# Ten slots instead of eight in the feed-forward weight ring, and the first normalisation's beta moved to TensorE

## The diff under test

The ring of the feed-forward stage gets 10 slots, five double ones. The fourth additional split buffer (`wHmore3`, `wLmore3`) leaves the place of the new slots; its low part now takes the place of `u2f`, so VectorE waits for the last reader of `u2f` before its first use. Beta of the first normalisation is no longer spread and copied: `skip` adds it by matmuls of a selecting matrix, scaled by ALPHA on ScalarE, with the rows of beta, straight into the final sum. Gamma is still spread, in 4 pieces, and VectorE multiplies by it in four steps `x1`; GpSimd has no work left. The later pieces and the rows of the second gate come four pieces earlier in the plan.

```diff
--- before.py
+++ after.py
@@ -52,7 +52,7 @@
 PITCH = SLOT + 192
 HALF = SLOT // 2
 RING = 5
-MORE = 3
+MORE = 5
 W_RING = 4
 W_MORE = 4
 AHEAD = 6
@@ -82,7 +82,7 @@
     return units + [("dn", j, part, n) for part, n in ((0, 6), (6, 2)) for j in (PAIRS - 2, PAIRS - 1)]
 
 
-LN_PIECES = 12
+LN_PIECES = 8
 HALVES = [(what, i, start + n) for what, i, start, count in weight_units() for n in range(count)]
 FIRST_HALF = {(what, i): h for h, (what, i, part) in reversed(list(enumerate(HALVES)))}
 PART_HALF = {half: h for h, half in enumerate(HALVES)}
@@ -263,7 +263,9 @@
         start = FIRST_HALF["dn", n // 2] + 4 * (n % 2)
         at(start, ("lnrow", n))
         at(start + 3, ("lnrow_e", n))
-    at(FIRST_HALF["dn", 6], ("x1_move", 0))
+    for q in range(4):
+        at(FIRST_HALF["dn", 2 + q // 2] + 2 + 4 * (q % 2), ("x1", q))
+    at(FIRST_HALF["dn", 5], ("x1_move", 0))
     for n in range(2):
         start, i = FIRST_HALF["dn", LN_PIECES // 2 + n], 4 + 2 * n
         at(start, ("diag", i), ("diag", i + 1))
@@ -477,8 +479,8 @@
     g1row = over("g1row", [Q, D], F32, 128)
     res = over("res", [Q, D], F32, 32)
     nrm = over("nrm", [Q, D], F32, 40)
-    lnrow = over("lnrow", [4, D], F32, 88)
-    ln1r = over("ln1r", [OWN, 2, D], F32, 72)
+    lnrow = over("lnrow", [4, D], F32, 72)
+    ln1r = over("ln1r", [OWN, D], F32, 80)
     u2f = over("u2f", [P, KT, Q], F32, 96)
     u2H, u2L = over("u2H", [P, KT, Q], F32R, 100.25), over("u2L", [P, KT, Q], F32R, 104.5)
 
@@ -515,7 +517,7 @@
         o_ready osq_ready orms_ready orstd_ready o_step ot_done oh_ready ol_ready
         diag_ready grow_done grow_ready
         y_step stat_step sd_ready rstd_ready n_ready n_done uf2_ready uf2_vector u2h_ready u2l_ready
-        ln_vec ln_done ln_ready fold_step x1_step resid_in
+        ln_vec ln_done ln_ready sel_ready fold_step x1_step resid_in
         h_ready ht_done base_ready tap_step sil_ready prod_ready vh_ready vl_ready
         end_hi end_lo y_ready fold_done both_done both_ready scaled_ready fin_ready""".split()
     S = {n: nc.alloc_semaphore(n) for n in names}
@@ -523,13 +525,13 @@
     late_in = [nc.alloc_semaphore(f"late{n}_in") for n in range(LATE - 1)]
     end_in = [nc.alloc_semaphore(f"end{n}_in") for n in range(4)]
     landed = [nc.alloc_semaphore(f"ring{s}_in") for s in range(RING + MORE + 2)]
-    wH += [over(f"wHmore{s}", [P, HALF], F32R, kb) for s, kb in enumerate((56, 64, 128, 24))]
-    wL += [over(f"wLmore{s}", [P, HALF], F32R, kb + 4) for s, kb in enumerate((56, 64, 128, 24))]
+    wH += [over(f"wHmore{s}", [P, HALF], F32R, kb) for s, kb in enumerate((56, 64, 128, 120.75))]
+    wL += [over(f"wLmore{s}", [P, HALF], F32R, kb) for s, kb in enumerate((60, 68, 132, 96))]
     ring += [sb("more0", [P, SLOT], F32, at=ring_at + RING * SLOT * 4)]
     ring += [over(f"more{s}", [P, SLOT], F32, 8 * s - 8) for s in range(1, MORE)]
     ring += [over("key_slot", [P, SLOT], F32, 8 * X_SLOT_TILE), over("value_slot", [P, SLOT], F32, 128)]
     duo = [sb(f"duo{s}", [P, 2 * SLOT], F32, at=ring_at + 2 * s * SLOT * 4) for s in range(3)]
-    duo += [over("duo3", [P, 2 * SLOT], F32, 0)]
+    duo += [over("duo3", [P, 2 * SLOT], F32, 0), over("duo4", [P, 2 * SLOT], F32, 16)]
 
     def bank(b, rows=P, cols=T):
         return ps[0:rows, b, 0:cols]
@@ -655,19 +657,6 @@
                 sp.wait_ge(S["fin_ready"], n + 1)
                 sp.dma_start(out[:, cols], outf[:, cols]).then_inc(S["out_done"], 16)
             sp.wait_ge(S["out_done"], 16 * len(OUT_PARTS))
-
-        @block.gpsimd
-        def _(pool):
-
-            pool.wait_ge(S["n_done"], 4)
-            pool.wait_ge(S["ln_ready"], 8)
-            nc.gpsimd.tensor_tensor(out=nrm[0:OWN, :], in0=nrm[0:OWN, :], in1=ln1r[:, 0, :], op=ALU.mult)\
-                .then_inc(S["x1_step"], 1)
-            pool.wait_ge(S["x1_step"], 1)
-            for c, to in enumerate((x1[0:OWN, :], nrm[0:OWN, D // 2:D])):
-                cols = slice(c * D // 2, (c + 1) * D // 2)
-                nc.gpsimd.tensor_tensor(out=to, in0=nrm[0:OWN, cols], in1=ln1r[:, 1, cols], op=ALU.add)\
-                    .then_inc(S["x1_step"], 1)
 
         @block.scalar
         def _(act):
@@ -880,11 +869,13 @@
                            bias=vecs[:, V_ONE:V_ONE + 1]).then_inc(S["grow_ready"], 1)
                 elif step == "lnrow_e":
                     act.wait_ge(S["ln_done"], i + 1)
-                    if i < 8:
-                        A_(ln1r[:, i // 4, i % 4 * T:(i % 4 + 1) * T], bank(H_BANK[i % 2], OWN), ACT.Copy)\
-                            .then_inc(S["ln_ready"], 1)
+                    if i == 0:
+                        act.wait_ge(S["row_in"], 32)
+                        A_(sel[:, 1, :], sel[:, 1, :], ACT.Copy, scale=ALPHA).then_inc(S["sel_ready"], 1)
+                    if i < 4:
+                        A_(ln1r[:, i * T:(i + 1) * T], bank(H_BANK[i % 2], OWN), ACT.Copy).then_inc(S["ln_ready"], 1)
                     else:
-                        A_(ln2r[:, (i - 8) // 2, i % 2 * T:(i % 2 + 1) * T], bank(H_BANK[i % 2]), ACT.Copy)\
+                        A_(ln2r[:, (i - 4) // 2, i % 2 * T:(i % 2 + 1) * T], bank(H_BANK[i % 2]), ACT.Copy)\
                             .then_inc(S["ln_ready"], 1)
                 elif step == "rows_in":
 
@@ -902,7 +893,7 @@
                     A_(fold[:, 3, :], ident[:], ACT.Copy, scale=ALPHA).then_inc(S["fold_step"], 1)
                 elif step == "x1_move":
 
-                    act.wait_ge(S["x1_step"], 3)
+                    act.wait_ge(S["x1_step"], 4)
                     act.dma_start(x1[OWN:P, :], nrm[0:OWN, D // 2:D]).then_inc(S["resid_in"], 16)
                 elif step == "warm":
 
@@ -990,6 +981,8 @@
                         continue
                     raw, size = raw_half(i)
                     hi, lo = split_half(i)
+                    if W_SLOTS[i] == W_RING + W_MORE - 1 and W_BEFORE[i] is None:
+                        dve.wait_ge(S["u2l_ready"], 4)
                     dve.wait_ge(S["w_hi"], i + 1)
                     V.tensor_tensor(lo[:, 0:size], raw, hi[:, 0:size].bitcast(F32), ALU.subtract)\
                         .then_inc(S["w_lo"], 1)
@@ -1227,6 +1220,13 @@
                         for at in range(lo, hi, T // 2):
                             V.bn_stats(bst[:, 1, 2 * i + at * 2 // T, :], folded(i, at, at + T // 2))\
                                 .then_inc(S["stat_step"], 1)
+                elif step == "x1":
+
+                    cols = slice(i * T, (i + 1) * T)
+                    dve.wait_ge(S["n_done"], 4)
+                    dve.wait_ge(S["ln_ready"], i + 1)
+                    of = x1[0:OWN, cols] if i < 2 else nrm[0:OWN, cols]
+                    V.tensor_tensor(of, nrm[0:OWN, cols], ln1r[:, cols], ALU.mult).then_inc(S["x1_step"], 1)
                 elif step == "norm":
 
                     dve.wait_ge(S["stat_step"], 4)
@@ -1569,11 +1569,11 @@
                     if i == 0:
                         pe.wait_ge(S["row_in"], 32)
                     pe.wait_ge(S["h_ready"], i + 3)
-                    if i < 8:
-                        last = mm(bank(H_BANK[i % 2], OWN), sel[:, i // 4, OWN:2 * OWN],
-                                  lnrow[:, i % 4 * T:(i % 4 + 1) * T], True, True)
+                    if i < 4:
+                        last = mm(bank(H_BANK[i % 2], OWN), sel[:, 0, OWN:2 * OWN], lnrow[:, i * T:(i + 1) * T],
+                                  True, True)
                     else:
-                        r, c = 2 + (i - 8) // 2, i % 2
+                        r, c = 2 + (i - 4) // 2, i % 2
                         for side in range(2):
                             last = mm(bank(H_BANK[i % 2]), sel[:, r, (A_SIDE, B_SIDE)[side]],
                                       lnrow[:, (c + 2 * side) * T:(c + 2 * side + 1) * T], side == 0, side == 1)
@@ -1583,12 +1583,16 @@
                     if i == 0:
                         pe.wait_ge(S["fold_step"], 13)
                         pe.wait_ge(S["resid_in"], 16)
-                        pe.wait_ge(S["x1_step"], 3)
+                        pe.wait_ge(S["x1_step"], 4)
+                        pe.wait_ge(S["sel_ready"], 1)
                         pe.wait_ge(S["tap_step"], 16 * PAIRS)
                     if i == 1:
                         pe.wait_ge(S["grow_ready"], 8)
                     for lo, hi in FOLD_PARTS[i]:
                         mm(folded(i, lo, hi), fold[:, 3, :], x1[:, i * T + lo:i * T + hi], True, False)
+                        for side, place_of in enumerate((A_SIDE, B_SIDE)):
+                            at = side * D // 2 + i * T
+                            mm(folded(i, lo, hi), sel[:, 1, place_of], lnrow[:, at + lo:at + hi], False, False)
                 elif step == "fold":
 
                     for n, (lo, hi) in enumerate(FOLD_PARTS[i % 2]):
```

## The program it belongs to

```python
D_MODEL, SEQ, D_FF, CONV_WIDTH = 2048, 512, 5632, 3
DEEPNORM_ALPHA = 2.0 ** 0.25

def layer_norm(x, g, b):
    mu = jnp.mean(x, axis=-1, keepdims=True)
    var = jnp.mean(jnp.square(x - mu), axis=-1, keepdims=True)
    return (x - mu) * lax.rsqrt(var + LN_EPS) * g + b

def conv_ffn(u, w_up, conv_w, conv_b, w_down):
    h = u @ w_up
    hp = jnp.pad(h, ((0, 0), (CONV_WIDTH - 1, 0), (0, 0)))
    y = conv_b
    for j in range(CONV_WIDTH):
        y = y + conv_w[j] * hp[:, j:j + S, :]
    a, g = jnp.split(y, 2, axis=-1)
    return (silu(g) * a) @ w_down

mod = silu(c) @ w_ada + b_ada
sh1, sc1, g1, sh2, sc2, g2 = split(mod, 6)
u = x * (1 + sc1) + sh1
y = token_mixer(u, ...)
x = layer_norm(ALPHA * x + (1 + g1) * y, ln1_g, ln1_b)
u = x * (1 + sc2) + sh2
y = conv_ffn(u, w_up, conv_w, conv_b, w_down)
x = layer_norm(ALPHA * x + (1 + g2) * y, ln2_g, ln2_b)
```

## Baseline

| | before |
|---|---|
| time, median of 3 | 959.84 us |
| profiled execution, time | 954.9 us |
| profiled execution, span of its slowest core | 953.1 us |
| TensorE matmul (PE) busy | 849.4 us (89%), 3844 instructions |
| VectorE (DVE) busy | 846.6 us (89%), 1098 instructions |
| ScalarE (ACT) busy | 578.9 us (61%), 837 instructions |
| GpSimd (POOL) busy | 11.4 us (1%), 7 instructions |
| queue of the weight loads | 311.31 MB, 96.2% of the 16 DMA engines' span |
| read from HBM | 315.62 MB; 332 GB/s over the span |
| chain that ended last, by engine | DVE 36%, DMA 32%, PE 20%, ACT 7%, issue 5% |

### Profiler output for the unedited kernel

The page is one execution under the profiler, slowest core; times in us unless marked ns, Lnnn a source line. Parts: engine busy times, 40 slices in busy tenths (PEclk is TensorE's granted clock), DMA queues, the critical chain, the costliest instruction groups (busy, mean ns, idle before and its releaser), DMA issues.

```text
span 953.1 us, 10751 instructions; the slowest of 8 cores (948.4 to 953.1 us)
## 1 busy us (share of the span) xinstructions
PE 849.4 (89%) x3844; PEld 564.7 (59%) x3844; DVE 846.6 (89%) x1098; ACT 578.9 (61%) x837; POOL 11.4 (1%) x7
## 2 busy tenths in 40 slices
PE   4857879997888898989999799999999999899996
PEld 1645556784555467978875455556555555555554
DVE  5799898899899899988889999978979988888998
ACT  2311212634644554647777678797876877878884
POOL 0000000000000000000000000000004000000000
PEclk9978989898998999999999888888889999899998
DMA  8999999999999999999999999999999999999994
GB/s 275 342 338 332 333 337 339 340 332 336 340 342 342 335 340 338 342 338 327 332 340 344 341 334 336 346 344 343 341 342 340 333 332 344 356 331 337 344 338 163
DMA packets 39438, 317.11 MB, mean 333 GB/s; under 512 B 4469, under 2 KB 5047, under 8 KB 9812
## 3 DMA queue, kind: packets, MB, share of 16 engines
q1 hardware_dynamic: 38162, 311.31, 96.2%
q10 hardware_dynamic: 1223, 5.11, 1.6%
HBM read 315.62 MB, written 0.52 MB: 332 GB/s over the span
## 4 chain that ended last, share of the span: by engine, by line
DVE 36%; DMA 32%; PE 20%; ACT 7%; issue 5%; SPq 0%; ACTq 0%; DVEq 0%
PE ps L1316 20%; DMA duo<-w_pairs 14%; DMA ring<-w_stream 13%; DVE wL L994 11%; DVE ring L1007 11%; DMA ring<-w_ada_t 5%; DVE wLmore L994 4%; ACT wH L703 3%; DVE tmp L1049 1%; DVE uL L1054 1%; ACT wHmore L703 1%; DVE wsum L1151 0%; DVE zL L1185 0%; DVE yc L1293 0%; DVE yc L1299 0%
## 5 line engine op out<-in xcount | busy, mean ns | idle before, releaser
L1007 DVE CUSTOM_DVE_ANT_0 ring<-ring,csil 128x2048 f32<-128x2048 f32 x91 | 206.8, 2286 | 15.0 <-ACT csil L687 9.3
L703 ACT ACTIVATE wH<-ring 128x1024 fp32r<-128x1024 f32 (+1 forms) x138 | 138.5, 1041 | 101.1 <-DMA ring<-w_stream 91.3
L994 DVE TENSOR_TENSOR wL<-ring,wH 128x1024 fp32r<-128x1024 f32 (+1 forms) x136 | 158.0, 1206 | 34.6 <-ACT wH L703 34.0
L994 DVE TENSOR_TENSOR wLmore<-duo,wHmore 128x1024 fp32r<-128x1024 f32 x108 | 131.5, 1269 | 20.1 <-ACT wHmore L703 19.9
L994 DVE TENSOR_TENSOR wL<-duo,wH 128x1024 fp32r<-128x1024 f32 x108 | 125.2, 1219 | 21.4 <-ACT wH L703 20.8
L1316 PE MATMUL ps<-uH,wH 128*128 128x512 f32 x208 | 90.2, 434 | 41.9 <-DVE uL L1054 27.6
L703 ACT ACTIVATE wHmore<-duo 128x1024 fp32r<-128x1024 f32 x108 | 107.1, 1052 | 29.5 <-DMA duo<-w_pairs 27.8
L703 ACT ACTIVATE wH<-duo 128x1024 fp32r<-128x1024 f32 x108 | 105.9, 1048 | 27.3 <-DMA duo<-w_pairs 26.2
L1316 PE MATMUL ps<-uH,wL 128*128 128x512 f32 x208 | 88.4, 425 | 0.0
L1316 PE MATMUL ps<-uL,wH 128*128 128x512 f32 x208 | 88.1, 424 | 0.0
L706 ACT ACTIVATE uH<-tmp,mod 128x512 fp32r<-128x512 f32 x16 | 11.6, 723 | 109.5 <-DVE tmp L1049 109.5
(11 more groups left out here) (243 smaller groups left out, 1544.4 us busy)
## 6 DMA issues: line engine op xcount, KB each, us to landing
duo<-w_pairs SPq DMA_DIRECT2D x54, 2048.0 KB, 18.3
ring<-w_ada_t SPq DMA_DIRECT2D x91, 1024.0 KB, 13.1
ring<-w_stream SPq DMA_DIRECT2D x63, 1024.0 KB, 11.7
more<-w_stream SPq DMA_DIRECT2D x9, 1024.0 KB, 18.1
ring<-w_first SPq DMA_DIRECT2D x8, 912.0 KB, 11.6
xk<-x_t SPq DMA_DIRECT2D x16, 256.0 KB, 12.5
xn<-x_nat ACTq DMA_DIRECT2D x4, 1024.0 KB, 11.9
value_slot<-w_ada_t SPq DMA_DIRECT2D x4, 1024.0 KB, 12.9
```

The source lines that it names most:

```text
L703: A_(split_half(i)[0][:, 0:size], raw, ACT.Copy).then_inc(S["w_hi"], 1)
L994: V.tensor_tensor(lo[:, 0:size], raw, hi[:, 0:size].bitcast(F32), ALU.subtract)\
L1007: V.tensor_tensor_reduce(out=slot[:], in0=slot[:], in1=csil[:], scale=1.0, scalar=0.0, op0=ALU.mult, op1=ALU.add, accum_out=mod[:, i:i + 1])\
```

## Expected

The prediction took the kernel to be bound by its loads where the change acts, and by TensorE and VectorE in step at the very end. Its sum was 959.84 + 2.1 - 0.6 = 961.3 us, range 957.8 to 963.6 us.

## On the chip

The kernel needs nearly the same time, 0.47% more.

The changed kernel takes 963.15 us (median of six runs, 962.19 to 966.37 us), the kernel before 958.81 us in the same comparison (six runs, 957.75 to 960.33 us). The ratio is 1.0047, with a 95% interval of 1.003 to 1.0065: slower by 4.3 us. The profiled execution of the changed kernel took 962.26 us. That of the kernel before took 954.9 us, 3.9 us under its own median, so the two traces are further apart (7.4 us) than the medians, and I compare stretches of them rather than their spans. In some executions the cores of one die show a lower clock and the time is longer; the ratios leave these out, so a ratio and the difference of two medians can differ a little.

A forecast was written before the change was run, and what follows sets the result against it.

The forecast's parts named there:

- the sign and the place: Whole kernel: slower, 961.3 us against 959.84 us, with the added time in the skip steps' matmuls near the end.
- That more slots do not make the loads faster: Feed-forward loads, 650 to 750 us: DMA engines always busy, so more slots let loads be asked for earlier, not arrive faster.
- One reading beside it: Load-bound stretch from 650 to 750 us: VectorE, ScalarE and TensorE wait for weights there.
- the price of the matmuls of beta: Skip steps, 13 us before the end: two more matmuls of the same width each, 2048 columns, add 3.1 us.
- 1 us be absorbed by waits of TensorE for VectorE: At the end: short waits for VectorE between the halves absorb perhaps 1 us, leaving about 2.1 us on the path.
- The credit of 0.6 us for GpSimd's absence and the slots: Load rate from 700 to 750 us: the whole dip is worth 1.3 us, of which the change gains 0.6 us.
- the dip to 334 GB/s: Loads from 700 to 750 us: 334 GB/s against 343 GB/s just before; the whole dip is worth 1.3 us.
- The way to the other side: Weight loads held by slot releases: 1.3 us and as much again won, skips absorbed, about 957.5 us; no own chance given.

## Review

### Why the prediction came out as it did

The forecast was 961.3 us, 1.5 us above the 959.84 us of before. The change measured 963.15 us against 958.81 us: the sign and the place were right, and the size was off by a factor of nearly three. That the time still lies in the range of 957.8 to 963.6 us is in part luck: the last stretch grew by 6.6 us where the forecast had 2.1 us, and on another chip the same kernel measured 1.0094, which on the 959.84 us of before would be 968.9 us.

**The main cause** is the six matmuls that add beta of the first normalisation in the skip steps, the two steps that begin the final sum some 23 us before the end, where TensorE has no slack. Without them, all else as changed, the kernel was 4.5 us faster than the kernel before (ratio 0.9954, 0.9935 to 0.9973) on a chip where the kernel before took 971.1 us. With them and eight slots it was 2.9 us slower on that chip (1.003); the changed kernel with ten slots did not run there. It was 4.3 us slower in the main comparison (1.0047) and 9.0 us slower on a third chip (1.0094), where the kernel before took 953.7 us. In the traces of the main comparison the stretch from the first matmul of the skips to the start of the last fold steps, called the tail here, is 13.13 us before and 19.71 us after, medians of the eight cores, and it starts at the same time (929.58 and 929.21 us).

**That more slots do not make the loads faster** was right. The load rate from 650 to 700 us is 342 GB/s after and 343 GB/s before, with the DMA engines at 1.00 both times; a double load takes 24.3 us from issue to landing instead of 18.3 us. The kernel before with only the ten-slot ring measured 1.0012 (0.9994 to 1.0029). One reading beside it was wrong: TensorE did not wait for weights there to speak of, it was busy for 50.00 of these 50 us, at a mean granted clock of 0.81.

**The step that failed is the price of the matmuls of beta.** The prediction took 3.1 us for them, by width, from the 1.53 us that three matmuls of 1024 columns in all took, and let 1 us be absorbed by waits of TensorE for VectorE. What the traces show in its place:

- The skip block, the matmuls of these two steps, grew from 1.53 to 6.23 us on the four cores where the clock stayed at 1.00 to its end, 4.7 us more. Width explains 3.4 us of it: with matmuls of 128 rows and the same width in place of those of beta, the block took 4.97 us on the one core whose clock was 1.00 (and 5.74 us, median, with the clock at 0.81 for part or all of it on the other cores, against 1.87 us without them). The other 1.3 us lies where matmuls of 4 and of 128 rows change over. Within a run of 4-row records of 512 columns the starts are 0.43 us apart, as with 128 rows; a record beside a change takes 0.52 to 0.53 us, so each of the six changes costs about 0.2 us. The three old matmuls themselves now take 0.95 + 0.63 + 0.63 = 2.21 us.
- TensorE's clock falls to 0.50, the lower of its two levels (1.2 GHz), inside or behind this block on all eight cores, and in the same stretch on none of the eight before. This costs about 19.71 - 6.23 - 11.27 = 2.2 us by the medians, where 11.27 us is what the rest of the tail takes at full clock without waits (the median in the kernel with 128 rows). It is 1.4 to 1.5 us on four cores and 2.9 to 3.0 us on the other four, the slowest core among them. The prediction had no term for it. That the 4 rows bring it about was tested: with matmuls as wide and of 128 rows in their place the clock fell on no core in the tail, and that kernel measured 0.9988 (0.9971 to 1.0006). Whether it is the few rows themselves or the changes between 4 and 128 rows, which always go together here, is open.
- Next to nothing was absorbed. Before, the rest of the tail took 11.60 us, so the waits that could vanish were 0.3 us, not 1 us. Sum: 4.7 + 2.2 - 0.3 = 6.6 us, the growth of the tail.
- The place was read a little wrong too: the skips start 13 us before the last products of the down projection, but 23 us before the end of the span (930.11 of 953.1 us), and the last load lands at 940.7 us rather than at about 939 us.

On the clock, the Trainium skill ("TensorE: Matmul & The Clock Gate", Part 1) states that the array runs at 1.2 or 2.4 GHz according to how busy TensorE has recently been. The 0.50 and 1.00 of the rows agree with these two levels (the rows have 0.81 beside them); busy time as the profile shows it does not predict the fall, since TensorE was busy for 4.00 of 4.00 us both in the kernel whose clock fell and in the one whose clock stayed, and there the measurement decides.

**The credit of 0.6 us for GpSimd's absence and the slots** can't be confirmed as a number. It was argued from loads: the dip to 334 GB/s did go (341 GB/s after). In the main comparison the tail grew by 6.6 us and the time by 4.3 us, but the traces do not show where 2.3 us came back: only 0.4 us lies ahead of the tail, and the traced execution of the kernel before was 3.9 us faster than its median. On a chip whose clock was 0.83 to 0.87 in the feed-forward stage, some 5 us came back ahead of the tail: the kernel with beta on TensorE and eight slots reached the skips 4.8 us earlier than the kernel before with ten slots. On a third chip, at 0.96, nothing did, and moving GpSimd's work to VectorE by itself measured 0.9995 (0.9982 to 1.0007). Whether it is GpSimd's absence that pays where the clock is low, or the four spreading steps fewer (those of beta), is open. What is seen is the stretching: two subtractions of VectorE took 7.79 us beside GpSimd before, and none does after. The Trainium skill ("SBUF — State Buffer", "SBUF: two separate sides") states that VectorE and GpSimd hold a shared pair of ports one at a time, for a whole instruction, when VectorE reads two operands from SBUF and GpSimd reads SBUF too. The trace agrees: the first of the two, begun 1.3 us into GpSimd's 4.65 us product, took 4.44 us and ended 1.1 us behind that product; the second ended 1.1 us behind GpSimd's next instruction.

**The way to the other side**, that slot releases hold up loads more than the DMA share shows, did not come about (its parts, 1.3 us twice, add up to 957.2 us rather than the 957.5 us given): with eight slots or ten the share was 1.00 and, from 650 to 700 us, the rate the same (343 and 342 GB/s).

### What to carry to other kernels

Price a matmul that is added near the end by what stands around it in the queue, not by its width alone: six f32 matmuls of 4 rows cost 4.7 us where 128 rows of the same width cost 3.4 us, and the clock they left behind cost 1.4 to 3.0 us more. GpSimd's work moved to VectorE, eight more instructions in the middle of this load-bound kernel, changed nothing measurable (0.9995); TensorE's extra work near the end was paid nearly in full. So keep constants and biases out of the tail, or add them where an engine waits for loads. Ask of a deeper ring whether the DMA engines are ever idle; at a share of 1.00 it only lengthens the queue.

### What the runs showed that I had not expected

- TensorE's granted clock fell to 0.50 (from 1.00 on 22 cores, from 0.81 on two) with no idle time of TensorE since the start of the block, inside or just behind the f32 matmuls of 4 rows, on all 24 cores of the three traced kernels that had them in the skip steps, on three chips. In the five traces without them there, one of them with 128 rows at the same width, it fell in the tail on none of 40 cores.
- The same is seen earlier in the feed-forward stage, in the kernel before too. From 560 us to the skips the eight traces hold 95 falls to 0.50 with TensorE busy throughout the 5 us before (6 of them in the kernel before); all 95 came behind the 4-row matmuls that spread gamma and beta. On core 3 of the kernel before the clock is 0.50 from 753 to 756 us with TensorE busy for 3.00 of 3.00 us. What such a fall costs there was not tested.
- The same kernel's gain or loss differs by chip: the changed kernel was 1.0047 on one and 1.0094 on another. The kernel before took 958.8, 971.1 and 953.7 us on the three, and the clock between 560 and 930 us was the lowest (0.82 to 0.88) on the slowest.
